# A two-layer hybrid decoder step: the opening reordered, three buffers for the modulation slabs, and two output products in step

**Profiler page.** The page is one execution under the profiler, slowest core; times in us unless marked ns, Lnnn a source line. Parts: engine busy times, 40 slices in busy tenths (PEclk is TensorE's granted clock), DMA queues, the critical chain, the costliest instruction groups (busy, mean ns, idle before and its releaser), DMA issues.

```text
span 1985.5 us, 32959 instructions
## 1 busy us (share of the span) xinstructions
PE 1838.8 (93%) x13225; PEld 1651.7 (83%) x13225; DVE 1020.7 (51%) x1376; ACT 829.8 (42%) x1211; POOL 114.1 (6%) x166
## 2 busy tenths in 40 slices
PE   5999999898999999998999998977999999999993
PEld 3788999897998999998889998955878878878872
DVE  3266462755222322334664627544576576586583
ACT  3236534423222122223365344234466466475472
POOL 1000010000010100000000100002000000000002
PEclk8999999899999999998999999988999999999995
DMA  9642233323767674224222333119577587587574
GB/s 383 239 179 80 81 138 136 137 96 133 251 218 245 216 250 148 76 85 148 74 83 83 137 133 141 64 51 385 177 301 292 185 308 276 188 323 264 185 285 139
DMA packets 96823, 362.91 MB, mean 183 GB/s; under 512 B 12196, under 2 KB 12228, under 8 KB 94912
## 3 DMA queue, kind: packets, MB, share of 16 engines
q1 hardware_dynamic: 65824, 240.74, 33.9%
q0 software_dynamic: 30880, 120.47, 17.0%
HBM read 310.80 MB, written 50.36 MB: 182 GB/s over the span
## 4 chain that ended last, share of the span: by engine, by line
PE 81%; DVE 6%; DMA 6%; ACT 4%; issue 1%; SPq 1%; POOL 0%; POOLq 0%; DVEq 0%; ACTq 0%
PE ps L622 46%; PE ps L743 15%; PE ps L761 9%; PE ps L783 2%; DMA xs<-slots 2%; DMA first_ada<-weights 2%; PE ps L665 1%; DMA slots<-Yo_large 1%; DVE mf L1883 1%; PE ps L723 1%; PE ps L906 1%; PE ps L1016 1%; PE ps L894 1%; DVE wl L1568 1%; PE ps L703 1%
## 5 line engine op out<-in xcount | busy, mean ns | idle before, releaser
L622 PE MATMUL ps<-Hh,wh 128*128 128x260 f32 x2080 | 607.8, 292 | 27.8 <-DVE Hl L1807 22.4
L622 PE MATMUL ps<-Hl,wh 128*128 128x260 f32 x2080 | 594.3, 286 | 0.0
L622 PE MATMUL ps<-Hh,wl 128*128 128x260 f32 x2080 | 593.3, 285 | 0.0
L622 PEld LDWEIGHTS ps<-Hh,wh 128*128 128x128 f32 x2080 | 398.6, 192 | 47.9 <-issue 46.6
L622 PEld LDWEIGHTS ps<-Hl,wh 128*128 128x128 f32 x2080 | 398.5, 192 | 0.6
L622 PEld LDWEIGHTS ps<-Hh,wl 128*128 128x128 f32 x2080 | 398.8, 192 | 0.0
L1568 DVE TENSOR_TENSOR wl<-raw,wh 128x1024 fp32r<-128x1024 f32 x168 | 205.4, 1223 | 344.6 <-ACT wh L1202 343.9
L1202 ACT ACTIVATE wh<-raw 128x1024 fp32r<-128x1024 f32 x168 | 176.9, 1054 | 236.8 <-PE ps L622 236.7
L743 PE MATMUL ps<-further,XE 128*128 128x512 f32 (+1 forms) x840 | 189.2, 378 | 0.0
L743 PE MATMUL ps<-wh,XE 128*128 128x512 f32 (+1 forms) x592 | 182.2, 380 | 5.8 <-DVE XE L1682 5.8
L743 PEld LDWEIGHTS ps<-further,XE 128*128 128x128 f32 x840 | 146.6, 188 | 29.1
(11 more groups left out here) (371 smaller groups left out, 2683.8 us busy)
## 6 DMA issues: line engine op xcount, KB each, us to landing
raw<-weights SPq DMA_DIRECT2D x243, 512.0 KB, 3.4
more<-weights SPq DMA_DIRECT2D x192, 512.0 KB, 5.4
ada<-weights POOLq DMA_DIRECT2D x16, 1536.0 KB, 7.9
slots<-nothing POOLq DMA_DIRECT2D x28, 704.0 KB, 11.4
first_ada<-weights POOLq DMA_DIRECT2D x8, 2048.0 KB, 10.1
gates<-stage POOLq DMA_DIRECT2D x32, 260.0 KB, 2.8
first_ada<-weights SPq DMA_DIRECT2D x16, 512.0 KB, 16.2
g<-gates POOLq DMA_DIRECT2D x2, 3120.0 KB, 11.9
```

Source lines behind the costliest of these rows:

```text
L622: mm = pe.matmul(out, w, v[:, cols], start=first and q == 0, stop=last and q == 2)
```

**Starting point.**

| what | value |
|---|---|
| median of 3 runs | 1987.84 us (1986.02 to 1989.98) |
| profiled execution, its own time | 1987.0 us |
| its span in the profile | 1985.5 us |
| TensorE matmul busy | 1838.8 us, 93% |
| VectorE, ScalarE busy | 1020.7 us (51%), 829.8 us (42%) |
| chain that ended last, TensorE / VectorE / DMA / ScalarE | 81% / 6% / 6% / 4% |
| HBM read and written | 310.80 MB and 50.36 MB |

**Reference program.**

```python
def _layer(x, c, ada_w, ada_b, n1, n2, mix_params, ffn_params, is_moe, cache):
    mod = (jax.nn.silu(c) @ ada_w + ada_b)[:, None, :]
    sh1, sc1, g1, sh2, sc2, g2 = jnp.split(mod, 6, axis=-1)
    h = _rms(x, n1) * (1 + sc1) + sh1
    mix, new_state = _mixer(h, *mix_params, cache)      # ends in merged @ w_out
    x = x + g1 * mix
    h = _rms(x, n2) * (1 + sc2) + sh2
    ...
    f = _moe(h2, *ffn_params) if is_moe else _swiglu(h2, *ffn_params)
    x = x + g2 * f.reshape(b, s, d)
    return x, new_state
```

**Patch.** The constants' first part goes out from SyncE's queue, behind the first half of the input, and has its own semaphore. The scale chunk is folded after slab 8 instead of slab 13; ScalarE and VectorE split the first two weight slabs ahead of the scale instead of behind the row or the scaled tiles. The later groups rotate through three buffers; the first of them is requested once slab 15 has landed, the following one when the products of the group three before it are done. The first two output products of both layers run in step, block by block, and replace one product paced by its blocks and one after it.

```diff
-        first_ada = [at(f"first_ada{j}", [P, QUAD, 1024], F32, (H0 if j < 2 else B0) + j % 2 * 16384) for j in range(4)]
+        first_ada = [at(f"first_ada{j}", [P, QUAD, 1024], F32, a) for j, a in enumerate((H0, H0 + 16384, B0, B0 + 16384, G0 + 20800))]
...
-            return g if g < 2 else 2 + g % 2
+            return g if g < 2 else 2 + (g - 2) % 3
...
-                          ).then_inc(ada_next[g % 2], 16)
+                          ).then_inc(ada_later[(g - 2) % 3], 16)
...
             for k in range(0, KT, 4):
                 sp.dma_start(x[:, k:k + 4, :], xT[:, k:k + 4, :]).then_inc(sem(f"x_in{k // 4}"), 16)
+                if k == 0:
+                    sp.dma_start(cs[:, 0:C_BIAS], cst[:, 0:C_BIAS]).then_inc(sem("const_in"), 16)
...
-            pool.dma_start(cs[:, 0:C_BIAS], cst[:, 0:C_BIAS]).then_inc(sem("const_in"), 16)
-            pool.dma_start(cs[:, C_BS:C_END], cst[:, C_BS:C_END]).then_inc(sem("const_in"), 16)
+            pool.dma_start(cs[:, C_BS:C_END], cst[:, C_BS:C_END]).then_inc(sem("tables_in"), 16)
             pool.dma_start(wa[:], wa2).then_inc(sem("wa_in"), 16)
-            for i in range(FIRST // QUAD, ADA // QUAD):
-                pool.wait_ge(sem("ada_product"), QUAD * (i - 1))
+            pool.wait_ge(ada_full[FIRST - 1], 16)
+            later_load(pool, FIRST // QUAD)
+            for i in range(FIRST // QUAD + 1, ADA // QUAD):
+                pool.wait_ge(sem("ada_product"), QUAD * (i - 2))
                 later_load(pool, i)
...
-                    pe.wait_ge(ada_next[m // QUAD % 2], 16 * (m // (2 * QUAD) - 1))
+                    i = m // QUAD
+                    pe.wait_ge(ada_later[(i - 2) % 3], 16 * ((i - 4) // 3 + 1))
...
-                    pe.wait_ge(sem("const_in"), 32)
+                    pe.wait_ge(sem("const_in"), 16)
...
                     pe.wait_ge(sem("c_made"), 2)
+                    pe.wait_ge(sem("tables_in"), 16)
                     for m in range(FIRST):
                         first_products(m)
-                        if m == FIRST - 3:
+                        if m == CHUNK:
                             first_turn(0)
...
-                first_product(base["wo", l], jobs["wo", l], Hh, Hl, "M_made", upto("M_made", l, 0))
-                for k in range(1, KT):
+                first_two(base["wo", l], jobs["wo", l], Hh, Hl, "M_made", upto("M_made", l, 0))
+                for k in range(2, KT):
                     product8(base["wo", l], jobs["wo", l], k, 0, Hh, Hl)
-                    if k > 1:
-                        square_sum(k - 2)
+                    square_sum(k - 2)
...
-                        first_row(0)
                         for k in range(LEAD):
                             split_high(first, k - LEAD)
+                        first_row(0)
                         first_row(1)
...
                     if l == 0 and which == 0:
+                        for k in range(LEAD):
+                            split_low(base["w1", 0], k - LEAD)
                         dve.wait_ge(sem("ada_turned"), 1)
...
                         for k in range(KT):
                             scaled(k)
-                        for k in range(LEAD):
-                            split_low(base["w1", 0], k - LEAD)
                         dve.wait_ge(sem("ada_turned"), 2)
```

More of the change, by code:

```diff
@@ L348, in build @@
         ada_next = [sem(f"ada_next{i}") for i in range(2)]
+        ada_later = [sem(f"ada_later{i}") for i in range(3)]
         hi_made = [sem(f"hi_made{i}") for i in range(SLOTS)]
@@ L644, in product8 @@
                         for b in range(KT)])
[L646 to L651, removed]
             def first_two(s0, j0, xh, xl, made, seen):
@@ L810, in next_modulation @@
                     if k % GRP == 0:
-                        pe.wait_ge(ada_next[k // GRP % 2], 16 * (k // (2 * GRP)) + 80)
+                        pe.wait_ge(ada_next[k // GRP % 2], 16 * (k // (2 * GRP)) + 16)
                     products(ada[k // GRP % 2][:, k % GRP, :], k, 6)
@@ L1758, in _ @@
             dve.wait_ge(sem("x_in1"), 16)
-            dve.wait_ge(sem("const_in"), 32)
+            dve.wait_ge(sem("const_in"), 16)
+            dve.wait_ge(sem("tables_in"), 16)
             for l in range(L):
```

**Effect.** Faster: a run takes 0.55% less time than it did.

The kernel took 1976.56 us (median of 5 runs, 1973.16 to 1979.21) against 1986.72 us before (5 runs, 1985.61 to 1989.98). The ratio is 0.9945 with a 95% interval of 0.9929 to 0.9960, that is 10.9 us less (7.9 to 14.1) by the ratio; the two medians differ by 10.2 us. The profiled execution spans 1975.0 us, 10.5 us less than the one before. Lines of the kernel have moved by a few numbers: the main products are now L626, the modulation products L780, their folds L787.

A forecast was written before the change was run, and what follows sets the result against it. TensorE, busy for 93% of the span, was taken to set the time. The terms 5.3 + 6.1 = 11.4 us, with a little of the restart 12, led from 1987.84 to 1975.8 us, range 1971.0 to 1980.5.

The forecast's parts named there:

- The first term: Opening, before the first main product: the shift is added right behind its last fold, 5.3 us less, all on the path.
- The second term: Later slab groups: a third buffer removes TensorE's 4.3 us wait and 1.78 us of slow matmuls, 6.1 us less.
- Up to 2 us more: Later slab groups: TensorE restarting sooner, at a higher granted clock, could bring up to 2 us beyond the 6.1 us.
- The third term: Output products: two in step hide a wait that isn't there, 0 us, at worst some tenths for the second accumulator.
- The way to the other side: Groups 7 to 11 come late, five buffer waits of 4.3 us, 21.5 us, about 1998 us; slower was given 0.02.
- the sum stays to the end: Behind the opening: nothing later waits for a fixed moment, so the 11.4 us, with some restart 12, last to the end.

**Why the prediction was right.**

**The cause.** The gain was made in the first 66 us, by two edits. Folding the scale chunk after slab 8 instead of slab 13, one line, started the first main product at 39.83 us instead of 45.57. A third slab buffer removed a wait of 4.3 us and the slow restart behind it, and with it alone the kernel took 1981.76 us against 1988.18. With the fold alone it took 1982.72 us. With these two edits alone the fourth first-stage product started at 65.93 us (77.56 before, 65.25 with the whole change), and the kernel took 0.9928 of the time before (0.9910 to 0.9946); the whole change measured 0.9945 (0.9929 to 0.9960), 1976.56 us, where 1975.8 was forecast.

**The first term, 5.3 us: right, and measured 5.7.** The forecast was that VectorE's eight scaled tiles and two weight remainders would be done before the last shift slab has landed, so that the shift is added right behind its fold. The tiles were done at 33.50 us, the last shift slab was multiplied from 34.78 us, and its fold ended at 37.44. The 0.4 us on top is the shift fold itself, at 36.37 us instead of 36.82, since the scale fold no longer stands between the last shift slabs. That the slabs land no earlier held as well. Before, TensorE's weight load for the last of them waited until 34.93 us:

```profile
34.93 0.14 PEld L783 LDWEIGHTS ps<-first_ada,c_pad 128*32 128x32 f32 x4 [0.35 <-DMA first_ada<-weights]
```

After, it is 34.78 us. The slabs come at 410 GB/s, one every 1.28 us, and are now what the first product waits for.

**What in the reorder did it was not told apart in the forecast.** It named the constants, the fold and the splits together. The fold alone does the whole: the first product starts at 39.83 us with it and at 39.86 us with all three. The early constants bring the start of the square root 3.35 us forward (18.07 instead of 21.42 us), and TensorE then waits 3.95 us for slab 8. The splits ahead of the scale are worth 2.1 us with a late fold: with the whole change but for the fold's place the first product started at 43.50 us, against 45.57 before. With an early fold they are worth nothing, as VectorE is idle for 3.98 us there.

**The second term, 6.1 us: right.** It was the 4.3 us wait for group 6 and the 1.78 us that its products took longer at a lower clock. From the end of the first two products to the start of the fourth it was 17.87 us before and is 11.78 us with the whole change and with the buffers alone, which makes 6.09 us. The granted clock over the group's products in the kernel before was 0.50, the lower level of 1.2 GHz (columns: stretch, its length, busy us of TensorE, its weight loads, VectorE, ScalarE and GpSimd, granted clock, DMA share, GB/s):

```profile
73.92:77.56 3.64, 3.64 (x33) 1.45 (x33) 0.00 (x0) 0.00 (x0) 0.00 (x0) 0.50 0.77 311
```

"Up to 2 us more" from an earlier restart of TensorE was hoped for, and some 0.6 us of it went into the forecast of 12 us; no row gave that price. The pair of traces shows 14.12 against 13.61 us for the first two products, so 0.51 us of the 12.31. Without the changed opening and the third buffer they took 14.12 to 14.48 us in three traces, with one or both 13.15 to 14.37 us in five. The ranges overlap, and with the two edits alone it was 14.37 us: a gain cannot be told from scatter here, nor ruled out.

**The third term, 0 us: right.** Running the first two output products in step was forecast to bring nothing, as TensorE had no wait for the merged tiles. With this step put in alone the time was 1.0003 (0.9993 to 1.0013) of that before, and the start of these products lost some 0.24 us in layer 0.

**The way to the other side did not come.** It was that groups 7 to 11 would each wait 4.3 us for their buffer, and the time would be about 1998 us. After the change TensorE waits for no slab after 35 us. From 45 to 60 us it is busy throughout, and the transfers run at 394 GB/s (columns as above):

```profile
45.00:60.00 15.00, 15.00 (x160) 13.25 (x159) 2.94 (x3) 3.95 (x6) 1.48 (x2) 1.00 1.00 394
```

The transfers are at work all the time there, yet the groups are ahead of their use. Group 7, the first that still has to wait for its buffer, was requested at 55.66 us and landed 11.2 us later (its issue on GpSimd in the timeline; its size and the us to its landing among the DMA issues):

```profile
55.66 0.74 POOL L435 DMA_DIRECT2D first_ada<-weights  x1 [17.85 <-PE ps L780]
```

```profile
first_ada<-weights POOLq DMA_DIRECT2D x1, 2048.0 KB, 11.2
```

That is at 66.9 us, 4.3 us before its products start at 71.21 us. Group 6 (37.07 + 21.5 = 58.6 us) had 4.8 us to spare, and groups 8 to 11 more.

**From 12.3 us in the traces to 10.9 us in the times.** The forecast held that the sum stays to the end. Behind the opening the kernels do the same work but for the output products, and the largest step of the offset between their traces, 3.0 us, stands in the expert stage, at one transfer that took 9.60 us in the kernel before and 11.03 us in the kernel after. In between the offset had moved, too, to 16.07 us at about 420 us and back to 13.45; what moved it was not followed up. With the fold and the buffers alone it held: their fourth product starts 11.63 us earlier than before, and the transfer in the expert stage 11.83 us earlier (1450.34 instead of 1462.17 us). So the gain of the opening does reach that stage. The step of 3.0 us stands as well between two traces of the kernel before, which spanned 1985.5 and 1989.0 us: 2.9 us of that came at this transfer. So it does not come with the change alone. The 12.3 us lie inside the measured 7.9 to 14.1, and the interval is too wide to say whether all of them reached the end.

**What to carry to other kernels.**

When an engine is late, look first at where in the order its input is released: here five slab products too many stood in front of a fold, and moving that one line brought the first product forward as far as the whole reorder did. An early load or an early split gains only if it was what came last; the wait behind it takes the rest. A wait of TensorE costs more than its own length when the clock falls in it: here a buffer that removed 4.3 us of waiting brought 6.1.

**What the runs showed of the hardware.**

A short wait can cost more than its length. In the expert stage one transfer of 1 MB took 9.56 to 9.65 us in three traces and 10.86 to 11.13 us in five, with no difference in the program at that place. After the short one TensorE had been idle for 0.7 to 0.8 us. Four small matmuls came first, and the 12 behind them took 2.79 us. After the long one it had been idle for 2.0 to 2.3 us, and the 12 took 4.34 or 4.35 us. The windows over these matmuls, in the kernel before and in the kernel after (columns as above):

```profile
1472.50:1475.40 2.90, 2.90 (x16) 2.32 (x15) 1.93 (x3) 2.77 (x4) 0.00 (x0) 1.00 1.02 408
```

```profile
1460.50:1464.90 4.40, 4.40 (x15) 3.44 (x14) 2.91 (x4) 2.87 (x4) 0.00 (x0) 0.61 1.02 409
```

The granted clock is 1.00 after the short wait, the full 2.4 GHz; its mean is 0.61 over the stretch after the long one, which was mostly at the lower 1.2 GHz. Between these two traces 1.43 us more of transfer (11.03 against 9.60 us) made the stretch to the end of the 12 matmuls 3.0 us longer.

The Trainium skill ("TensorE: Matmul & The Clock Gate", HAM oscillation — how this bites in real kernels) describes a matmul kernel that waits for a transfer in each round and then restarts at the lower clock. The traces here agree: after TensorE had waited 4.3 us for group 6, its 32 matmuls ran at a granted clock of 0.50 and took 3.64 us instead of 1.86. The same page of the Trainium skill (Part 1: The HAM clock gate (the "warmup" mystery)) says that the moment at which the clock rises varies from run to run of one kernel. The two traces of the kernel before agree, with 14.12 and 14.48 us for the same 96 matmuls.
